# A new order of the attention steps, with every bias product of the probabilities on VectorE and only loads on GpSimd

### What does this kernel compute?

```python
win_sum = cs[:, 1:, gi] - cs[:, lo, gi]
outs.append(win_sum / cnt - uf[:, :, gi])
...
logits = jnp.einsum('bnqkgd,bnjkd->bnkgqj', qb, kband).astype(jnp.float32) * (HEAD_DIM ** -0.5)
logits = logits + bias
mask = band_mask(nb)[None, :, None, None]
logits = jnp.where(mask, logits, NEG_INF)
p = jax.nn.softmax(jnp.concatenate([logits, sink], axis=-1), axis=-1)[..., :-1]
out = jnp.einsum('bnqkgd,bnjkd->bnqkgd', p.astype(v.dtype), vband)
```

### Which lines change?

The two halves of a step are ordered by key block and not by head. TensorE does the weighted values right behind the scores of the next step, ahead of the pooling matmuls. Two small matmuls add the sink to the denominator in PSUM (a selecting matrix `pick` against the sink as a bf16 value and its remainder), and ScalarE's Ln reads the bank. The `mod_columns` get a bank of their own in each step, which ScalarE empties, and the stage rotates over 8 banks where it had 7. All 64 bias products are VectorE's, which before had 18 of them. GpSimd only issues loads.

```diff
         def weighted(v, n):
-            e.wait_ge(*at("pt_d", (v, n)))
-            e.wait_ge(*at("pt_p", (v, n)))
-            for p in range(2):
-                for kb in range(2):
+            e.wait_ge(*at("pt_d", (v, n, 1, 1)))
+            for kb in range(2):
+                for p in range(2):
                     e.matmul(banks[bo][p * 64:(p + 1) * 64, :], vS[:, n + kb, p * 64:(p + 1) * 64], pt[p][kb],
                              start=kb == 0, stop=kb == 1, tile_position=(0, p * 64))
...
+            for p in range(2):
+                o = e.matmul(banks[bd][p * 64:(p + 1) * 64, :].rearrange("p (c q) -> p c q", c=4), pick[:, p * 64:(p + 1) * 64],
+                             sinkb[:, 4 * v:4 * v + 4].unsqueeze(2).to_broadcast([128, 4, 128]),
+                             start=False, stop=True, tile_position=(0, p * 64))
...
+        K.span = 8
...
         for i in range(16):
             v, n = i // 8, i % 8
             scores(v, n)
+            if i:
+                weighted((i - 1) // 8, (i - 1) % 8)
             for unit in USTEP[i]:
                 pool_in(*unit)
             mod_columns(i)
-            if i:
-                weighted((i - 1) // 8, (i - 1) % 8)
...
+        K.span, K.turn = 7, 0
```

ScalarE:

```diff
         def inverse(v, n):
-            e.wait_ge(*at("den", (v, n)))
-            e.activation(out=den_t, in_=den_t, func=AF.Ln).then_inc(*up("lden", (v, n)))
+            bd = K.held.get(("dd", v, n), 0)
+            e.wait_ge(*at("ov", (v, n)))
+            if (v, n) != (0, 0):
+                e.wait_ge(*at("attn", (v, n - 1) if n else (0, 7)))
+            e.activation(out=den_t, in_=banks[bd], func=AF.Ln).then_inc(*up("lden", (v, n)))
...
+        def mod_columns(c):
+            b = K.held.get(("modc", c), 0)
+            e.wait_ge(*at("ada", (ADA_MIX[-1], c)))
+            for n, i in enumerate(ADA_MIX):
+                e.activation(out=mod[:, 16 * i + c:16 * i + c + 1], in_=banks[b][:, n:n + 1], func=AF.Identity,
+                             bias=bada[:, 16 * i + c:16 * i + c + 1], scale=1.0).then_inc(*up("modc", (i, c)))
...
-            for p in range(2):
-                for kb in range(2):
+            for kb in range(2):
+                for p in range(2):
...
-                    e.activation(out=e_t[kb], in_=banks[b], func=AF.Exp, scale=8.0).then_inc(*up("ex", key))
+                    e.activation(out=e_t[p], in_=banks[b], func=AF.Exp, scale=8.0).then_inc(*up("ex", key))
+                if i and kb == 0:
+                    inverse((i - 1) // 8, (i - 1) % 8)
             for unit in USTEP[i]:
                 pool_in(*unit)
-            if i:
-                inverse((i - 1) // 8, (i - 1) % 8)
+            mod_columns(i)
```

VectorE (`POOL_PARTS` is `[(1, 1), (2, 1), (2, 2), (2, 3)]`, and each level of the window sums is now a part of its own), and GpSimd:

```diff
-            e.tensor_tensor(out=den_t.rearrange("p (c q) -> p c q", c=4), in0=banks[bd].rearrange("p (c q) -> p c q", c=4),
-                            in1=esink[:, 4 * v:4 * v + 4].unsqueeze(2).to_broadcast([128, 4, 128]),
-                            op=ALU.add).then_inc(*up("den", (v, n)))
...
         for i in range(16):
             v, n = i // 8, i % 8
...
+            probabilities(v, n, 0)
             if i % 2 == 0:
                 pooling = pool(i // 2)
-            norm = normalize((i - 1) // 8, (i - 1) % 8) if i else iter((0, 0))
-            next(pooling)
-            next(norm)
-            if i % 2 == 1:
+            parts = POOL_PARTS[i // 4][i % 2]
+            if parts > 1:
                 next(pooling)
-            next(norm)
...
+            if i:
+                normalize((i - 1) // 8, (i - 1) % 8)
+            probabilities(v, n, 1)
+            for part in range(parts - 1 if parts > 1 else 1):
+                next(pooling)
+        normalize(1, 7)
...
-                    if not by_pool(v, n, p, kb):
-                        continue
-                    e.wait_ge(*at("ex", ("s", v, n, p, kb)))
...
-                    e.tensor_tensor(out=PT[n % 2][p][kb], in0=e_t[kb].rearrange("p (a b) -> p a b", a=2),
-                                    in1=ebias[v][:, (2 * kb + p) * 512:(2 * kb + p + 1) * 512].rearrange("p (a b) -> p a b", a=2),
-                                    op=ALU.mult).then_inc(*up("pt_p", (v, n, p, kb)))
```

More of the change, by code:

```diff
@@ L56, in begin @@
         self.turn = 0
+        self.span = 7
     def up(self, name, key, by=1):
@@ L71, in bank @@
             b = self.turn
-            self.turn = (b + 1) % 7
+            self.turn = (b + 1) % self.span
         before = self.held.get(b)
@@ L264, in build_program @@
     den_t = tmpB[:, 0:512]
+    pick = tmpC[:, 1040:1104].bitcast(BF16)
+    sinkh, sinkb = tmpC[:, 1104:1108].bitcast(BF16), tmpC[:, 1108:1112].bitcast(BF16)
     r2 = [tmpC[:, 0:512], tmpC[:, 512:1024]]
@@ L356, in build_program @@
     USTEP = [UUNITS[3 + 3 * i // 2:3 + 3 * (i + 1) // 2] for i in range(16)]
+    POOL_PARTS = [(1, 1), (2, 1), (2, 2), (2, 3)]
     SUMS_AFTER = {4: [0], 5: [1, 2], 6: [3, 4], 7: [5, 6]}
-    def by_pool(v, n, p, kb):
-        return kb == 1 or (p == 1 and n > 0)
     def outputs_behind(mp, mm, tb, w):
@@ L770, in weighted @@
             pt = PT[n % 2]
-            e.wait_ge(*at("pt_d", (v, n)))
-            e.wait_ge(*at("pt_p", (v, n)))
-            for p in range(2):
-                for kb in range(2):
+            e.wait_ge(*at("pt_d", (v, n, 1, 1)))
+            for kb in range(2):
+                for p in range(2):
                     e.matmul(banks[bo][p * 64:(p + 1) * 64, :], vS[:, n + kb, p * 64:(p + 1) * 64], pt[p][kb],
                              start=kb == 0, stop=kb == 1, tile_position=(0, p * 64))
-                for kb in range(2):
-                    o = e.matmul(banks[bd][p * 64:(p + 1) * 64, :], ones[:, 0:64], pt[p][kb],
-                                 start=kb == 0, stop=kb == 1, tile_position=(0, p * 64))
+            for kb in range(2):
+                for p in range(2):
+                    e.matmul(banks[bd][p * 64:(p + 1) * 64, :], ones[:, 0:64], pt[p][kb],
+                             start=kb == 0, stop=False, tile_position=(0, p * 64))
+            for p in range(2):
+                o = e.matmul(banks[bd][p * 64:(p + 1) * 64, :].rearrange("p (c q) -> p c q", c=4), pick[:, p * 64:(p + 1) * 64],
+                             sinkb[:, 4 * v:4 * v + 4].unsqueeze(2).to_broadcast([128, 4, 128]),
+                             start=False, stop=True, tile_position=(0, p * 64))
             o.then_inc(*up("ov", (v, n)))
@@ L789, in mod_columns @@
         def mod_columns(c):
-            if c == 0:
-                _, before = K.bank(("modc",), 7)
-                e.wait_ge(*K.empty(before))
+            b, before = K.bank(("modc", c))
+            e.wait_ge(*K.empty(before))
             for n, i in enumerate(ADA_MIX):
@@ L796, in mod_columns @@
                 for kc in range(16):
-                    o = e.matmul(banks[7][:, 16 * n + c:16 * n + c + 1], t[:, kc, :], sc[:, kc:kc + 1], start=kc == 0, stop=kc == 15)
+                    o = e.matmul(banks[b][:, n:n + 1], t[:, kc, :], sc[:, kc:kc + 1], start=kc == 0, stop=kc == 15)
                 o.then_inc(*up("ada", (i, c)))
@@ L818, in pe @@
         e.wait_ge(*at("qn", ("k", 0, 2)))
+        e.wait_ge(*at("sink", 0))
         for i in range(16):
@@ L1093, in inverse @@
         def inverse(v, n):
-            e.wait_ge(*at("den", (v, n)))
-            e.activation(out=den_t, in_=den_t, func=AF.Ln).then_inc(*up("lden", (v, n)))
+            bd = K.held.get(("dd", v, n), 0)
[3 more added lines that the diff above has]
+            e.activation(out=den_t, in_=banks[bd], func=AF.Ln).then_inc(*up("lden", (v, n)))
+            K.empties(("dd", v, n), "lden", (v, n))
             e.wait_ge(*at("lden", (v, n)))
@@ L1106, in pool_in @@
             K.empties(("u", ch, tb), "u_s", (ch, tb))
+        def mod_columns(c):
[4 more added lines that the diff above has]
+                             bias=bada[:, 16 * i + c:16 * i + c + 1], scale=1.0).then_inc(*up("modc", (i, c)))
+            K.empties(("modc", c), "modc", (7, c))
         def pool_mix(g):
             if g == 1:
-                e.wait_ge(*at("pt_d", (0, 7)))
-                e.wait_ge(*at("pt_p", (0, 7)))
+                e.wait_ge(*at("pt_d", (0, 7, 1, 1)))
             for cc2 in range(2):
@@ L1129, in scalar @@
                     e.wait_ge(*at("score", key))
-                    if i or p:
-                        before = (v, n, 0, kb) if p else ((i - 1) // 8, (i - 1) % 8, 1, kb)
-                        e.wait_ge(*at("pt_p" if by_pool(*before) else "pt_d", before))
-                    e.activation(out=e_t[kb], in_=banks[b], func=AF.Exp, scale=8.0).then_inc(*up("ex", key))
+                    if i or kb:
+                        before = (v, n, p, 0) if kb else ((i - 1) // 8, (i - 1) % 8, p, 1)
+                        e.wait_ge(*at("pt_d", before))
+                    e.activation(out=e_t[p], in_=banks[b], func=AF.Exp, scale=8.0).then_inc(*up("ex", key))
                     K.empties(key, "ex", key)
+                if i and kb == 0:
```

(70 more changed lines are left out.)

### What does the profiler show before the change?

How to read it: one execution, slowest core, us unless ns; L and a number is a source line. 1 busy time by engine, 2 the same in 40 slices (tenths; PEclk the granted TensorE clock), 3 DMA queues, 4 the chain that set the end, 5 groups by cost and what they waited for, 6 DMA issues and landing times.

```text
span 2713.8 us, 46434 instructions; the slowest of 8 cores (2708.0 to 2713.8 us)
## 1 busy us (share of the span) xinstructions
PE 2504.3 (92%) x15267; PEld 1403.1 (52%) x15267; DVE 1526.6 (56%) x2387; ACT 799.6 (29%) x1447; POOL 728.2 (27%) x844
## 2 busy tenths in 40 slices
PE   0478999999999999998769999998999999999999
PEld 0256677777777777545434444443444444444444
DVE  0265766666666665533644555336566666666666
ACT  1345344444444342565430000025111111111110
POOL 1148455555555550004530000000000000000000
PEclk9889999999999999999889999998999999999999
DMA  9999777777777775257763444444445454444543
GB/s 209 175 129 142 105 118 120 121 122 119 121 121 118 117 118 96 43 98 122 128 110 69 79 78 83 77 81 69 80 78 93 72 93 79 85 87 78 93 71 139
DMA packets 76551, 280.51 MB, mean 103 GB/s; under 512 B 8608, under 2 KB 9248, under 8 KB 76064
## 3 DMA queue, kind: packets, MB, share of 16 engines
q0 software_dynamic: 71136, 257.46, 58.8%
q1 hardware_dynamic: 5184, 20.07, 2.2%
HBM read 526.53 MB, written 8.39 MB: 197 GB/s over the span
## 4 chain that ended last, share of the span: by engine, by line
PE 86%; DVE 5%; issue 3%; ACT 2%; DMA 1%; another core or an unknown queue 1%; POOL 1%; SPq 0%; DVEq 0%; ACTq 0%; POOLq 0%
PE ps L476 20%; PE ps L629 19%; PE ps L492 10%; PE ps L639 10%; PE ps L855 8%; PE ps L715 4%; PE ps L859 4%; PE ps L462 4%; PE ps L585 2%; DVE xT_s L1253 2%; DMA xT_s<-xT 1%; PE ps L437 1%; PE ps L619 1%; POOL acc L1642 1%
## 5 line engine op out<-in xcount | busy, mean ns | idle before, releaser
L1253 DVE SCALAR_TENSOR_TENSOR xT_s<-ps,der,xT_s 128x512 f32<-128x512 f32 (+2 forms) x1024 | 687.1, 686 | 321.9 <-PE ps L462 110.0
L1642 POOL TENSOR_TENSOR acc<-prod,acc 128x512 f32<-128x512 f32 x280 | 371.0, 1325 | 323.4 <-ACT prod L975 300.4
L639 PE MATMUL ps<-act,ring 128*128 128x512 bf16 x1408 | 336.5, 379 | 0.0
L492 PE MATMUL ps<-act,ring 128*128 128x384 bf16 x1728 | 329.8, 326 | 0.4 <-DVE xT_s L1253 0.2
L476 PE MATMUL ps<-hT,ring 128*128 128x288 bf16 x2064 | 286.8, 286 | 15.6 <-DVE act L1337 14.2
L975 ACT ACTIVATE prod<-ring,scf 128x512 f32<-128x512 bf16 x300 | 210.9, 714 | 138.1 <-POOL acc L1642 75.2
L476 PEld LDWEIGHTS ps<-hT,ring 128*128 128x128 bf16 x2064 | 198.9, 98 | 85.5 <-issue 28.5
L629 PE MATMUL ps<-hT,ring 128*128 128x512 bf16 x1008 | 238.1, 379 | 0.0
L855 PE MATMUL ps<-hT,ring 128*128 128x512 bf16 x1024 | 232.9, 381 | 3.0 <-ACT mixedT L1117 3.0
L1299 DVE TENSOR_TENSOR f1h<-f1h,ps 128x288 f32<-128x288 f32 x258 | 115.6, 452 | 208.0 <-PE ps L476 197.6
L639 PEld LDWEIGHTS ps<-act,ring 128*128 128x128 bf16 x1408 | 137.8, 98 | 166.1
(11 more groups left out here) (167 smaller groups left out, 2951.6 us busy)
## 6 DMA issues: line engine op xcount, KB each, us to landing
ring<-w_f_gu POOLq DMA_DIRECT2D x176, 512.0 KB, 7.3
ring<-w_ada POOLq DMA_DIRECT2D x144, 512.0 KB, 8.6
ring<-w_f_down POOLq DMA_DIRECT2D x88, 512.0 KB, 6.5
xT_s<-xT SPq DMA_DIRECT2D x16, 576.0 KB, 42.4
ring<-w_ga POOLq DMA_DIRECT2D x16, 512.0 KB, 6.3
ring<-w_up POOLq DMA_DIRECT2D x16, 512.0 KB, 6.7
ring<-w_gb POOLq DMA_DIRECT2D x16, 512.0 KB, 7.1
ring<-w_o POOLq DMA_DIRECT2D x16, 512.0 KB, 6.3
```

The costliest lines, as they stand in the source:

```text
L492: o = e.matmul(banks[b][:, 0:384], tile[:, 512 * jj + 128 * (m % 4):512 * jj + 128 * (m % 4) + 128], act[(GD * (t // 4) + jj) % 8][:, b0:b ...
L639: o = e.matmul(banks[b], tiles["d"][:, 512 * jj + 128 * (m % 4):512 * jj + 128 * (m % 4) + 128], act2[(GD * g + jj) % 8][:, tb * 512:tb * ...
L1253: e.scalar_tensor_tensor(out=xT[:, m, b0:b1], in0=banks[b][:, 0:b1 - b0], scalar=gate_v[gate][:, m:m + 1], in1=xT[:, m, b0:b1], op0=ALU.mu ...
L1642: e.tensor_tensor(out=accb if kc == 15 else acc, in0=prod[kc % 2], in1=acc, op=ALU.add).then_inc(*up("acc", micro))
```

### What were the times without the change?

| what | value |
|---|---|
| time, median of 3 runs | 2715.76 us (2715.56 to 2731.05) |
| the profiled execution: its own time, its span | 2715.33 us, 2713.8 us |
| spans of the cores | 2708.0 to 2713.8 us |
| busy: PE, DVE, ACT, POOL | 2504.3, 1526.6, 799.6, 728.2 us |
| chain of work that ended last, by engine | PE 86%, DVE 5%, issue 3%, ACT 2% |
| between 1255 and 1400 us: ScalarE idle ahead of Ln, for the denominator from VectorE | 47.8 us in 16 waits |
| same stretch: GpSimd idle, for ScalarE's exponents | 46.8 us in 15 waits |
| same stretch: TensorE idle ahead of a DMA | 1.7 us in 1 wait |

### Faster or slower?

New time over old: 0.9874, so faster.

The kernel after takes 2685.11 us in the median of 4 runs; its ratio to the kernel before is 0.9874 (95% interval 0.9840 to 0.9908), 1.3% faster. The profiled execution took 2686.37 us (before: 2715.33 us).

What follows compares the result with a forecast made beforehand. The prediction took a chain from engine to engine in the attention stage, with no engine full, as the bound; 16 steps each 2 us shorter save 32 us, nearly all on the path, giving 2684 us, range 2664 to 2706 us.

Steps and rivals of the forecast that it cites:

- A chain from engine to engine, and no full engine, sets the pace before the change: Attention stage: exponents, GpSimd products, denominator, inverse and normalization set the pace, about 10 us a step; TensorE busy 106 of 150 us.
- The chain gets shorter because products at 1.59 us become products at 0.69 us: Attention stage: products taking 1.59 us each on GpSimd would take 0.69 us, shortening the chain between engines.
- the leading term: Attention stage: the claimed shortening of the chain by products at 0.69 us in place of 1.59 us.
- VectorE's 0.69 us for the sink and a wait for VectorE go: Attention stage chain: VectorE's 0.69 us sink instruction and a wait for VectorE disappear; the wait was given no size.
- GpSimd's products slow VectorE, and the adds will fall to about 1.2 us: VectorE in the attention stage: with GpSimd silent, adds over 1039 columns fall from 2.06 us to near 1.2 us.
- The DMAs let no step fall much below 7.5 us: Attention stage loads: 20.6 MB at about 165 GB/s take 125 us, so a step can't fall much below 7.5 us.
- the prefetch that can be put off: Attention stage loads: about 15 us of the 125 us of DMA time are prefetch that can be put off.
- VectorE needs 83 us for 14 steps, TensorE 85 to 90 us: Attention stage after the change: each engine needs about 6 us a step; VectorE with waits 7.5 to 8 us.
- Sixteen steps shorter by 2 us give 32 us, nearly all on the path: Attention stage: 16 steps each 2 us shorter save 32 us, nearly all on the path since gates wait for the last normalization.
- The way to the other side, adds that are slow by themselves: VectorE in the attention stage: adds stay at 2.1 us, VectorE reaches 8.7 us, a step 10.9 us, giving 2730 us.

### Why was the prediction right, and where a step of it was not?

The main cause of the 1.3%: in the old order the denominators went to ScalarE by way of VectorE, which was in its pooling sums, so the PSUM bank of the weighted values came free up to 8.8 us after they began, and TensorE stood idle for it 32.3 us in 8 waits. After the change the bank is free within 3.5 to 4.6 us. Two kernels show it that are alike but for this: the new one with weighted values, inverse and normalization put back to the end of each step and with 7 banks, where the stage took 126.0 us with the sink in PSUM and 142.6 us with the sink on VectorE. It is the largest part that the runs isolate, and not the whole. The full gain needs the products off GpSimd too (137.7 us with them put back, 126.4 without), and 155.6 - 142.6 = 13.0 us came with the order by key block, the pooling parts and the modulation columns, which no run separates.

- *A chain from engine to engine, and no full engine, sets the pace before the change.* Right. With three quarters of each of the 32 `w_ada` loads left out the stage of the old kernel kept its length (157.1 against 156.8 us), and with the loads whole TensorE was idle for 44.2 us of it.
- *The chain gets shorter because products at 1.59 us become products at 0.69 us.* This step failed as the leading term. All products moved to VectorE with nothing else changed gave a ratio of 0.9997 (0.9957 to 1.0038) and a stage of 155.6 us. The products ran beside the critical way; the denominators ran along it. With the new order around it the same move was worth 11.3 us of the stage (137.7 to 126.4 us), because then TensorE's longest wait, 23.7 us, was the one for GpSimd's products.
- *VectorE's 0.69 us for the sink and a wait for VectorE go.* Right, but named in half a sentence, with no size for the wait, and the largest single part that the runs isolate: 12.6 to 16.6 us of the stage. The row that showed it was ScalarE's 47.8 us of idle time for VectorE's denominators, read as one link among several and not as the one in front of a bank that TensorE needs.
- *GpSimd's products slow VectorE, and the adds will fall to about 1.2 us.* Right in size (2.06 to 1.24 us, and 1.10 to 0.23 us for 16 columns), but it brought nothing while VectorE's order held the sink back: in the old order with silent GpSimd the adds took 1.24 us, and TensorE waited for the bank for 32.9 us. The Trainium skill, "SBUF — State Buffer", section "SBUF: two separate sides", states that a VectorE instruction with two SBUF inputs and a GpSimd instruction that reads SBUF take turns at a shared port pair, each for its whole length, while the other is blocked. The adds over 1039 columns, which read two SBUF inputs, agree with that: 2056 ns beside GpSimd's products, 1242 ns without them.
- *The DMAs let no step fall much below 7.5 us.* Right. The 16 steps took 7.9 us each at a DMA share of 1.00 and 161 GB/s, and with three quarters of the `w_ada` data left out 7.1 us. Mis-sized was the prefetch that can be put off, which was given 15 us: 20.38 MB passed in the stage after the change and 21.07 MB in the stage before it, so at most 0.7 MB was put off, about 4 us at 161 GB/s.
- *VectorE needs 83 us for 14 steps, TensorE 85 to 90 us.* VectorE was busy for 86.5 us in 16 steps, 5.4 us a step where 6 were forecast. TensorE was busy for 106.9 us, 6.7 us a step where 6 were forecast: its clock came back only to 0.92, and its matmuls for the sink, 7.0 us in all, had not been counted.
- *Sixteen steps shorter by 2 us give 32 us, nearly all on the path.* Measured: 30.4 us of the stage, 29.0 us of the profiled executions. That the sum held was luck in so far as its leading term by itself brought 1.2 us. It held because the DMAs bound it, as the forecast had said: the four kernels here that have the sink in PSUM and all products on VectorE took 124.9 to 126.4 us with 7 banks or 8 and with the weighted values in either place.
- *The way to the other side, adds that are slow by themselves.* It did not come: the adds were slow only beside GpSimd. Its sum was off besides. By the forecast's own terms VectorE's 83 us with 20 adds at 2.1 in place of 1.2 us are 101 us, or 7.2 us a step and not 8.7, and 8.7 with 2 us of waits are 10.7 us and not 10.9.

### What carries over to other kernels?

Where TensorE waits for an instruction whose output it does not read, look for the PSUM bank, and follow the way back to the instruction that empties it; an engine that stands in that way with other work ahead in its order costs more than its own 0.7 us. Move that work out of the way (here into an accumulation already running in PSUM) before making the bulk work around it faster: alone, the faster bulk work here brought 1.2 us, and afterwards 11.3 us. When several edits each leave a stage at the same length, ask what resource is full there; a run with less of that work shows it, as here the one with a quarter of each load did (126.4 to 114.3 us).

### What did the runs show of the hardware?

- VectorE beside GpSimd: a 16-column instruction took 1101 ns beside GpSimd's products and 228 ns with none, and its product of 512 columns 693 ns before, 686 ns after and 992 ns (median 693, longest 1746) in the new order with GpSimd's products back. A reading: how much an instruction loses depends on whether a GpSimd product is under way when it comes.
- TensorE's clock: 0.87 of full over the stage with 44.2 us of idle time, 0.92 with 19.5 us, 0.96 with 12.8 us (114.3 - 101.5). In the kernel before, 4 matmuls of 384 columns took 1.44 us from 1344.86 us on, right behind 3.62 us of idle time, 360 ns each, with the weight loads of that stretch starting 0.32 us apart. The Trainium skill, "TensorE: Matmul & The Clock Gate", section "What's actually happening", states two levels, 1.2 GHz when idle and 2.4 GHz when busy. By an estimate from it 384 columns are 320 ns at the lower level and 160 ns at the higher one, so these rows agree with the lower one.
- The weight loads, which turn f32 in memory into bf16 in SBUF, ran at 161 to 165 GB/s (as written) on the slowest core wherever their share of the stage was 1.00 or 1.01, and in the kernel after at 161 to 166 GB/s on all 8 cores at once. The median time from issue to landing of a `w_ada` tile rose from 9.5 us (share 0.80) to 13.4 us (share 1.00), and TensorE still waited for DMAs only 8.3 us in the stage. With only the products moved off GpSimd it was already 12.0 us, at a share of 0.84.
